# The prompt's queries, keys and compressed branch moved into the compression stage, and one more gate unit ahead of the low-rank products

## The diff under test

- Compression: the prompt's queries are turned before the last pair's first products, and the scores of the compressed keys are computed after five of its 32 steps. Mask, exponential, sum and weights follow on VectorE and ScalarE; the weights' and the keys' turns are interleaved with the last second products. Prompt attention begins with its first unit's scores. The weights are no longer masked again after the exponential; a factor takes out rows that see no key. To make room, tiles are shared (`qk`, `sorted`, and `hid0`, `kdup` on others).
- Time mixing: gate unit 4 moves ahead of the low-rank products, so the later ones are 5 and 6, and then 7 on. VectorE waits for the shift parameters only at the column that needs them. The products with the old states move from the last chunk to the first (`old_states`). The 32 pages that are loaded ahead, 10 of which GpSimd issued, are now all issued by SyncE, 9 of them as soon as the bonus products are done; the states' stores move from SyncE's queue to ScalarE's. GpSimd's output terms wait for the first chunk's state.

```diff
+                sp.wait_ge(bonus_mm, 4)
+                pages_ahead(sp, 1, 0, 9, pages_in, 1)
                 sp.wait_ge(gram, NCH)
-                pages_ahead(sp, 0, 0, 8, pages_in)
-                pages_ahead(sp, 0, 8, 8, pages_in)
+                pages_ahead(sp, 0, 0, 16, pages_in, 2)
+                kvc_rows(sp, 0)
+                sp.wait_ge(tok_mm, 3 * NCH - 1)
+                pages_ahead(sp, 1, 9, 7, pages_in, 1)
+                kvc_rows(sp, 1)
                 sp.wait_ge(s_out, NCH - 1)
                 sp.dma_start(io["wkv_p"], S[:]).then_inc(out_dma, 16)
-                sp.wait_ge(tok_mm, 3 * NCH - 1)
-                for i in range(2):
-                    sp.dma_start(rows_of(ahead[i]), io["kvc"][2 * i * P:2 * i * P + 2 * P, :].rearrange("(i p) n -> p i n", p=P)
-                                 ).then_inc(kvc_in, 16)
-                pages_ahead(sp, 1, 0, 6, pages_in)
                 sp.wait_ge(oa_ready, 2)
                 sp.dma_start(io["oa_dram"][:, :, 0:TPR], BD[:, :, 0:TPR]).then_inc(out_dma, 16)
-                for pr in range(4):
-                    sp.wait_ge(sf_out, pr + 1)
-                    sp.dma_start(io["wkv_s"][:, pr], S0[:, pr]).then_inc(out_dma, 16)
-                    if pr == 2:
-                        sp.wait_ge(oa_ready, 3)
-                        sp.dma_start(io["oa_dram"][:, :, TPR:T], BD[:, :, TPR:T]).then_inc(out_dma, 16)
+                sp.wait_ge(oa_ready, 3)
+                sp.dma_start(io["oa_dram"][:, :, TPR:T], BD[:, :, TPR:T]).then_inc(out_dma, 16)
                 sp.wait_ge(shift_dma, 16)
                 sp.wait_ge(cw_in, 80)
                 sp.wait_ge(kvc_in, 32)
-                sp.wait_ge(pages_in, 16 * 22)
-                sp.wait_ge(out_dma, 16 * 7)
+                sp.wait_ge(pages_in, 16 * 32)
+                sp.wait_ge(out_dma, 16 * 3)
...
+                if cs.start == 12:
+                    eng.wait_ge(par_in, 16)
...
-                pool.wait_ge(table_in, 16)
-                pool.wait_ge(tok_mm, 3 * NCH - 1)
-                pages_ahead(pool, 1, 6, 10, pages_pool)
-                pool.wait_ge(pages_pool, 16 * 10)
...
-                dve.wait_ge(par_in, 16)
...
-                for u in range(1, 4):
+                for u in range(1, 5):
                     gate_value(u)
...
-                gate_value(4)
...
+                    if early == 0:
+                        act.wait_ge(s_init, 1)
+                        act.wait_ge(sat_mm, 1)
+                        A(SAT[:, :, :, 0:TSM], psSAT[:, :, :, 0:TSM], ACT.Copy).then_inc(sat_out, 1)
...
+                for pr in range(4):
+                    act.wait_ge(sf_out, pr + 1)
+                    act.dma_start(io["wkv_s"][:, pr], S0[:, pr]).then_inc(states_out, 16)
+                act.wait_ge(states_out, 64)
...
-                            pe.wait_ge(gate_out, {2: 4, 3: 3}[u])
+                            pe.wait_ge(gate_out, {2: 4, 3: 5}[u])
...
+                def old_states():
+
+                    pe.wait_ge(s0_in, 16)
+                    for pr in range(4):
+                        for b in range(NB):
+                            for h in halves:
+                                s4 = slice(TPR + TS * b, TPR + TS * b + TS)
+                                last = M(psSAT[h, pr, :, TS * b:TS * b + TS], S0[h, pr, b, :], AR[h, pr, :, s4],
+                                         start=True, stop=True)
+                    last.then_inc(sat_mm, 1)
...
+                    if early == 0:
+                        old_states()
+                    if c == 0:
+                        pe.wait_ge(sat_out, 1)
...
+        cols = qk[:, 0:4].rearrange("p m n -> p (m n)").rearrange("p (k l n) -> p k l n", k=2, l=32)
+        byl = sorted_rows[:].rearrange("p (r k l b n) -> p r k l b n", r=2, k=2, l=16, b=2)
         bias = t("c_bias", [P, 1])
-        hid0, hid = t("c_hidp", [P, 2, NKC_P]), [t(f"c_hid{h}", [P, 2, 2 * NKC_S]) for h in range(2)]
+        hid = [t(f"c_hid{h}", [P, 2, 2 * NKC_S]) for h in range(2)]
+        hid0 = hid[0][:, :, 0:NKC_P]
...
+                def turn_queries():
+                    pe.wait_ge(q_in, 16 * 8)
+                    for m in (2, 3, 0, 1):
+                        if m == 3:
+                            pe.wait_ge(kc_out, NPAIR - 2)
+                        if m == 0:
+                            pe.wait_ge(hid_out, 4 * NPAIR)
+                        for i in range(4):
+                            last = nc.tensor.transpose(rows_ps(m)[:, i * P:i * P + P], qrow[:, i, m].rearrange("p g d -> p (g d)"),
+                                                       cst["ident"])
+                        last.then_inc(rows_mm, 1)
+
+                def scores_compressed():
+                    pe.wait_ge(rows_out, 4)
+                    for m in range(4):
+                        for i in range(4):
+                            for g in range(2):
+                                o = NKC_P * (4 * i + m)
+                                last = nc.tensor.matmul(psC[:, g, o:o + NKC_P], qk[half[g], m, i * P:i * P + P], kcT_p[half[g], g, :],
+                                                        start=True, stop=True)
+                    last.then_inc(c_mm, 1)
+
+                def turn_keys(br):
+                    pe.wait_ge(ahead_in, 16 * 5)
+                    pe.wait_ge(rows_out, 4 + br)
+                    for i in range(4):
+                        last = nc.tensor.transpose(rows_ps(4 + br)[:, i * P:i * P + P], krow[:, br, i], cst["ident"])
+                    last.then_inc(k_mm, 1)
+
+                def turn_compressed(i):
+                    pe.wait_ge(c_ready, 1)
+                    if i == 1:
+                        pe.wait_ge(hid_out, 4 * NPAIR + 4)
+                    if i >= 2:
+                        pe.wait_ge(cT_out, i - 1)
+                    for g in range(2):
+                        for m in range(4):
+                            o = 512 * g + m * P
+                            last = nc.tensor.transpose(psCT(i)[:, o:o + P], Ec[:, g, 4 * i + m, :], cst["ident"])
+                    last.then_inc(cT_mm, 1)
...
+                        if r == NPAIR and l == 5:
+                            scores_compressed()
...
+                    if r == NPAIR:
+                        turn_queries()
                     first(r)
                     if r >= 2:
                         turn(r - 2)
                     second(r - 1)
+                turn_compressed(0)
+                turn_keys(0)
                 turn(NPAIR - 1)
                 second(NPAIR)
+                turn_compressed(1)
+                turn_compressed(2)
+                turn_keys(1)
+                turn_compressed(3)
                 turn(NPAIR)
...
+                def queries_turned(n, m):
+                    act.wait_ge(rows_mm, n + 1)
+                    A(qk[:, m], rows_ps(m), ACT.Copy, scale=0.125).then_inc(rows_out, 1)
+
+                def keys_turned(br):
+                    act.wait_ge(k_mm, br + 1)
+                    A(qk[:, 4 + br], rows_ps(4 + br), ACT.Copy).then_inc(rows_out, 1)
+
+                def compressed_turned(i):
+                    act.wait_ge(cT_mm, i + 1)
+                    A(pcT[0:NKC_P, i].rearrange("p g m q -> p (g m q)"), psCT(i), ACT.Copy).then_inc(cT_out, 1)
+
                 for r in range(2, NPAIR + 1):
                     hidden(r)
+                    if r == NPAIR - 1:
+                        for n, m in enumerate((2, 3, 0, 1)):
+                            queries_turned(n, m)
                     root(r - 1)
+                    if r == NPAIR - 1:
+                        act.wait_ge(c_in, 1)
+                        A(Ec[:], Ec[:], ACT.Exp).then_inc(c_exp, 1)
+                compressed_turned(0)
+                keys_turned(0)
+                compressed_turned(1)
                 root(NPAIR)
+                compressed_turned(2)
+                keys_turned(1)
+                compressed_turned(3)
...
+                def compressed_weights():
+                    neg = cst["cmpneg_p"].rearrange("p (i n) -> p i n", i=4).unsqueeze(2).to_broadcast([P, 4, 4, NKC_P])
+                    any_visible = cst["cmp_p"][:, 0:1]
+                    dve.wait_ge(c_mm, 1)
+                    for g in range(2):
+                        link(V.tensor_tensor(tiles(Ec[:, g]), tiles(psC[:, g].rearrange("p (u n) -> p u n", n=NKC_P)), neg, ALU.add))
+                    link(V.reduce_max(cm[:], Ec[:], AX_X))
+                    V.tensor_tensor(Ec[:], Ec[:], cm[:].unsqueeze(3).to_broadcast([P, 2, 16, NKC_P]), ALU.subtract
+                                    ).then_inc(c_in, 1)
+                    dve.wait_ge(c_exp, 1)
+                    link(V.reduce_sum(cs[:], Ec[:], AX_X))
+                    link(V.reciprocal(cs[:], cs[:]))
+                    link(V.tensor_scalar(cs[:, :, 0:4], cs[:, :, 0:4], any_visible, None, ALU.mult))
+                    dve.wait_ge(ahead_in, 16 * 5)
+                    for g in range(2):
```

(113 more changed lines are left out.)

48 lines of the change are left out of this document (2 added, 46 removed).

## The computation

```python
# time mixing (RWKV-7): low-rank decay, in-context rate and gate, then the delta-rule state
w_log = -softplus(-(w0 + tanh(w_lo) @ w_decay_up)) - 0.5
a = sigmoid(a0 + a_lo @ w_iclr_up)
g = sigmoid(g_lo) @ w_gate_up
y, wkv_new = wkv_scan(r_h, heads(decay), k_h, v_h, -kk, kk * a_h, wkv_prev)
# merge gates of the later merge: "gate units" of 128 columns
gate_a, gate_b = sigmoid(z[..., OFF_MG:OFF_MG + D_MODEL]), sigmoid(z[..., OFF_MG + D_MODEL:])
# compression: blocks of 32 rows, stride 16, of the prompt and of the sample's paged cache
hid = silu(einsum('bnlgd,ldf->bngf', blocks + pe[:, None, :], w1) + b1)
kc, vc = rms_norm(hid_k @ w2_k, kc_norm), hid_v @ w2_v
# prompt attention, per block of queries: compressed, selected and window branches
s_c = einsum('btgmd,bngd->btgmn', qg, kc)            # 31 compressed keys
p_c = masked_softmax(s_c, c_idx * 16 + 31 <= t)
o_c = einsum('btgmn,bngd->btgmd', p_c, vc)
...
o = g[:, :, 0] * o_c + g[:, :, 1] * o_s + g[:, :, 2] * o_w
```

## Baseline

| what | value |
| --- | --- |
| time, median of 3 runs | 1476.81 us (1475.05 to 1483.13) |
| the profiled execution's own time | 1479.74 us |
| its span | 1478.0 us |
| mean granted TensorE clock | 0.913 |
| TensorE busy | 1244.9 us, 84% of the span |
| VectorE busy | 508.3 us, 34% |
| ScalarE busy | 269.6 us, 18% |
| GpSimd busy | 213.8 us, 14% |
| TensorE busy, granted clock, 231 to 260 us (low-rank products) | 26.13 of 29 us, 0.71 |
| the same, 480 to 500 us (end of time mixing) | 4.22 of 20 us, 0.67 |
| the same, 560 to 580 us (end of the compression) | 13.97 of 20 us, 0.89 |
| the same, 580 to 600 us (start of prompt attention) | 11.62 of 20 us, 0.59 |
| the same, 600 to 620 us | 14.34 of 20 us, 0.75 |

### Its profile

The page is one execution under the profiler, slowest core; times in us unless marked ns, Lnnn a source line. Parts: engine busy times, 40 slices in busy tenths (PEclk is TensorE's granted clock), DMA queues, the critical chain, the costliest instruction groups (busy, mean ns, idle before and its releaser), DMA issues. The chain is left out here.

```text
span 1478.0 us, 26188 instructions
## 1 busy us (share of the span) xinstructions
PE 1244.9 (84%) x10510; PEld 768.7 (52%) x10510; DVE 508.3 (34%) x1108; ACT 269.6 (18%) x564; POOL 213.8 (14%) x249
## 2 busy tenths in 40 slices
PE   6999998998999597795588999599888788888882
PEld 5557874778998465442357755333333333333330
DVE  5232025834664454782453034312101101101113
ACT  2004012301221123562010022211001101101100
POOL 0012000204002350252300000111111111111100
PEclk9999997997999698798799999799999989999996
DMA  7242011244002783334776930599999999999994
GB/s 284 99 152 72 0 47 54 66 120 54 4 5 86 233 246 96 109 94 169 245 272 224 373 118 29 198 363 406 400 411 409 401 410 411 411 403 412 413 392 185
DMA packets 93643, 327.90 MB, mean 222 GB/s; under 512 B 25657, under 2 KB 61930, under 8 KB 79226
## 3 DMA queue, kind: packets, MB, share of 16 engines
q1 hardware_dynamic: 75306, 294.74, 52.9%
q0 software_dynamic: 10704, 23.86, 4.9%
q10 hardware_dynamic: 7520, 7.69, 1.6%
HBM read 309.45 MB, written 28.85 MB: 229 GB/s over the span
## 5 line engine op out<-in xcount | busy, mean ns | idle before, releaser
L2895 DVE TENSOR_TENSOR e_g<-e_g,PS 64x512 f32<-64x512 f32 x32 | 22.1, 690 | 304.0 <-ACT e_g L2857 304.0
L2792 PE MATMUL PS<-first,e_xs 128*64 128x512 f32 x352 | 88.8, 663 | 20.7 <-DMA first<-in_w_exp_up 20.0
L2792 PE MATMUL PS<-big,e_xs 128*64 128x512 f32 x352 | 85.6, 642 | 20.7 <-DMA big<-in_w_exp_up 20.0
L2792 PE MATMUL PS<-second,e_xs 128*64 128x512 f32 x320 | 75.5, 626 | 16.5 <-DMA second<-in_w_exp_up 16.3
L1029 PE MATMUL PS<-scr 128*128 128x272 f32 x352 | 83.4, 399 | 2.9 <-DMA scr<-in_w_gates 1.9
L2731 POOL DMA_INDIRECT xe<-scratch_h_dram,toks x32 | 30.3, 947 | 353.2 <-PE PS L2782 268.5
L1029 PEld LDWEIGHTS PS<-scr 128*128 128x128 f32 x352 | 67.7, 193 | 17.9 <-DMA scr<-in_w_gates 2.3
L329 PE MATMUL PS<-p_w,scr 128*128 128x512 f32 (+1 forms) x192 | 72.7, 540 | 2.5 <-ACT p_ev L378 2.5
L318 PE MATMUL PS<-scr,p_w 128*128 128x272 f32 (+2 forms) x320 | 73.9, 393 | 0.0
L2792 PEld LDWEIGHTS PS<-first,e_xs 128*64 128x64 f32 x352 | 30.4, 152 | 78.0 <-issue 77.1
L2857 ACT ACTIVATE e_g<-PS 64x512 f32<-64x512 f32 x32 | 18.9, 590 | 285.1 <-PE PS L2792 285.1
(11 more groups left out here) (573 smaller groups left out, 2137.5 us busy)
## 6 DMA issues: line engine op xcount, KB each, us to landing
first<-in_w_exp_gate SPq DMA_DIRECT2D x11, 2048.0 KB, 28.6
first<-in_w_exp_up SPq DMA_DIRECT2D x11, 2048.0 KB
first<-in_w_exp_down SPq DMA_DIRECT2D x11, 2048.0 KB, 23.4
big<-in_w_exp_gate SPq DMA_DIRECT2D x11, 2048.0 KB, 28.0
big<-in_w_exp_up SPq DMA_DIRECT2D x11, 2048.0 KB, 32.4
big<-in_w_exp_down SPq DMA_DIRECT2D x11, 2048.0 KB
second<-in_w_exp_up SPq DMA_DIRECT2D x10, 2048.0 KB, 33.8
second<-in_w_exp_gate SPq DMA_DIRECT2D x10, 2048.0 KB, 28.6
```

The costliest lines, as they stand in the source:

```text
L2792: last = M(ps, xs[:, b, c, :], w[s][m][:, c * DE:c * DE + DE], start=(c == 0), stop=(c == KC - 1))
L2895: V.tensor_tensor(g[:, b, :], g[:, b, :], psU, ALU.mult).then_inc(h_out, 1)
```

## Timing with the edit

New time over old: 0.9918, so faster.

The change makes the kernel faster: 1464.71 us (1463.25 to 1471.83, 7 runs) against 1478.44 us before on the same chips (1475.05 to 1484.0, 7 runs). The ratio is 0.9918, with a 95% interval from 0.9901 to 0.9935. That is 0.8%. The spans of the two profiled executions are 1478.0 and 1462.8 us.

What follows compares the result with a forecast made beforehand. The prediction took TensorE to set the pace in all three stages touched. Its terms, 3 + 5 + 19 - 10 = 17 us faster, gave 1461 us, with a range of 1451 to 1472.

Steps and rivals of the forecast that it cites:

- Prompt attention: Prompt attention: work moved away, TensorE's waits for weights and compressed branch, and its turns go; 19 us taken out.
- Compression: Compression: query transposes, a wait for hidden values, ScalarE's copies, score products and end turns cost 10 us.
- Front of time mixing: Before the first low-rank product: a fourth gate unit fills TensorE's 2.87 us wait, shift parameters free VectorE; 3 us gained.
- Chunks of time mixing: Time mixing's chunks: no term in the sum; only a risk of waiting for old states now wanted first.
- Hand-over to the compression: Time mixing into compression: stores on ScalarE's queue and earlier page loads let the last store leave sooner; 5 us gained.
- The way to the other side: Compression's last normalisation delayed, TensorE's clock lower, 15 us or more back; time mixing waits for old states; about 1482 us.

## Looking back

### Why the prediction was right in its sum and wrong in its terms

I predicted 1461 us from a sum of -17 us (which is the profiled span of 1478.0 less 17; from the median of 1476.81 it would have been 1460), and the kernel moved by -13.7 us (1478.44 to 1464.71), inside my range of 1451 to 1472. But the main cause is not the one that I put first. **All of the gain comes from time mixing: with the time-mixing half of the change alone the kernel takes 1459.76 us, and with the prompt's half alone 1482.51 us, slower than before. The largest part of it is the gate unit put ahead of the low-rank products: with that unit alone put back the kernel took 1474.59 us.**

- **Prompt attention, predicted -19 us, measured -0.9.** This is the step that failed, and it failed in the prediction's first sentence: that TensorE sets the pace in all three stages. In prompt attention it does not. On TensorE the estimate was good: from its first product to its last the stage fell from 101.8 us (583.85 to 685.65) to 80.6 us (569.99 to 650.58). But the stage also holds a queue on SyncE that starts with it: 64 page loads of some 1.2 to 1.3 us each (32 in 38.79 us), a 4 MB copy behind them, and the stores of the attention's output behind that. The stage's barrier waits for all of it: 27.9 us from the issue of the copy to the next stage's first load before, 26.8 us after. TensorE's next wait grew from 15.73 to 36.02 us. With the copy put ahead of the page loads the changed kernel's stage fell from 113.59 to 105.30 us. When 16 of the page loads were issued by GpSimd instead, after its own work, it fell to 99.85 us, and the kernel to 1457.93 us; the same edit without the prompt's half gave a stage of 122.24 us and 1471.82 us, since GpSimd was through 21.3 us later in the stage. So the 21 us were real and stood off the path.
- **Compression, predicted +10 us, measured +4.1.** Mis-sized in the right direction. The score products took 3.76 us, and the turns at the end stand in waits for VectorE that were there anyway: two of 3.8 us each became 2.5 and 0.7. With a next stage that gives nothing back, this is a plain loss: 87.0 to 87.6 us in four kernels without the moved work, 90.2 to 94.5 us in six with it.
- **Front of time mixing, predicted -3 us, measured -6.8.** The mechanism was right as far as it went, the size too small. I counted TensorE's wait of 2.87 us and did not count that the clock is low behind it: ahead of the wait a pair of low-rank products took 1.12 us, behind it a pair of the same shape 2.07 us, and so for all the rest of them. With the extra gate unit, products that are ready by then, TensorE comes to the products when all inputs are there, has no wait, and runs them at 2.4 GHz (granted clock 1.00 from 231 to 260 us, 0.71 before). With only that unit put back the kernel took 1474.59 us, 9.9 us more than the full change by the medians and about 6 us by the ratios to the kernel before; its trace has 5.5 us of that in the front and 3.5 us in the chunks. By either measure it is the largest single part of the gain that was tried. I had the clock of this stretch in my table, and no term of the sum used it.
- **Chunks of time mixing, predicted 0, measured -5.7 us.** I gave the move of the products with the old states to the first chunk no term but a risk. At the last chunk they took 4.3 us, with a wait of 0.54 us and a lower clock behind them (0.66 from 445 to 455 us; 1.00 in the changed kernel's last chunk). With them alone put back there, the kernel took 1469.14 us; the trace gives about 3 us for them. Most of the rest goes with the gate unit: with that unit alone put back, the chunks with the hand-over took 3.5 us longer too, part of it at a granted clock of 0.73 where the changed kernel has 1.00. Why the unit reaches that far is open, and both figures come from one trace each.
- **Hand-over to the compression, predicted -5 us, measured -3.4** (TensorE idle 8.80 us instead of 12.20). The stores on ScalarE's queue did go out beside the others, from 469.98 us on, but the barrier still waits for landing data: SyncE's own last store, issued at 471.70 us, held it for 4.6 us more.

So the 18 us that did not come were made up for, mostly, by 9.5 us more in the front and the chunks of time mixing than predicted and by a compression that cost 6 us less; that the sum came out near is luck. The way to the other side that I had named, 15 us or more lost to a slower compression and to a wait for the old states, did not come: the compression grew by 4.1 us, and the chunks got shorter.

The Trainium skill, in "TensorE: Matmul & The Clock Gate", section "What's actually happening" of Part 1, says that TensorE's low clock is the default state and that activity releases it. The traces here agree: a pair of products of the same shape takes 1.12 us ahead of the wait and 2.07 us behind it, and with the wait filled by ready work the granted clock of the stretch is 1.00 instead of 0.71.

### What to carry to other kernels

Before work is moved out of a stage, look for what ends the stage, over all queues that its closing barrier waits for, and not for which engine is the busiest in it: a row that shows TensorE idle at the barrier (15.73 us here) with a DMA queue's wait beside it says that TensorE may have time to spare already. How much, that row does not say: with the copy ahead of the loads and time mixing alone, TensorE's work did end the stage and it still stood idle for 11.18 us, so only some 4 us of the 15.73 were to spare. A short idle stretch of TensorE in the middle of small products is worth more than its length, where the rows behind it are twice as long as those ahead of it; other ready work put in front of the products, as the gate unit is here, takes both away. If both halves of a change can be built apart, time them apart: here one alone was worth 18.7 us, and the other alone cost 4.1.

### What the runs showed of the hardware that I had not expected

- The issue of loads on one queue can hold a stage while the data paths are mostly idle. From 580 to 655 us of the changed kernel the DMA engines were busy for 0.29 to 0.43 of the time, while SyncE issued one page load after another, 64 of them in some 79 of the stage's 113.59 us. What makes one issue take 1.2 us was not tried. The Trainium skill, in "DMA: Bandwidth & Descriptors", section "Issuing engines are not separate DMA queues", says that starting DMAs from several engines saves only sequencer time, which is usually small beside the DMA itself. Here it was not small: with 16 of the 64 loads elsewhere, the changed kernel's stage was 13.7 us shorter. It depends on when the other engine is free: the same edit without the prompt's half made the stage 7.7 us longer (122.24 against 114.58).
- A large copy put in front of many loads on the same queue slowed their issue: in the changed kernel 32 page loads took 48.07 us behind the 4 MB copy and 40.06 us without it, and the next 32 took 39.56 and 38.79 us. Whether the queue or the shared DMA engines did it was not tried.
- In the changed kernel TensorE stood still for 3.13 us in the first chunk, between products whose inputs had been ready, with nothing in the profile that released it. All seven kernels that have the products with the old states in the first chunk show such a stop, of 1.96 to 3.76 us, and the kernel before and the one with them put back show none there; so it goes with that move. The cause is open.
